# A list scheduler for the convolution phase of a conformer/RWKV-7 trunk, and a ring buffer tracked in two halves

### What does this kernel compute?

```python
def _conformer_conv(h, buf, w_pw1, b_pw1, w_dw, b_dw, ln_g, ln_b, w_pw2, b_pw2):
    u = h @ w_pw1 + b_pw1                                   # D_MODEL = 1024 -> 2048
    u = u[..., :D_MODEL] * jax.nn.sigmoid(u[..., D_MODEL:])
    full = jnp.concatenate([buf.astype(u.dtype), u], axis=1)
    c = lax.conv_general_dilated(full, w_dw[:, None, :], window_strides=(1,), padding='VALID',
        dimension_numbers=('NWC', 'WIO', 'NWC'), feature_group_count=D_MODEL) + b_dw   # 31 taps
    ...
    cn = (cf - mu) * lax.rsqrt(var + LN_EPS) * ln_g + ln_b
    out = jax.nn.silu(cn) @ w_pw2 + b_pw2
    return out, full[:, -CONV_BUF:]

def _trunk(...):
    for i in range(DEPTH):                                  # DEPTH = 2
        hn = _rmsnorm(h, norm_mix[i])
        ...                                                 # i = 0: convolution, i = 1: RWKV-7
        h = h + out
        h = h + _sqrelu_mlp(_rmsnorm(h, norm_mlp[i]), w_mlp_in[i], w_mlp_out[i])
```

### What does the change do?

The scheduler moves out of `rwkv` into a method, `P.schedule`, that takes one flat list and a duration for each engine; an instruction can bring its own duration. A unit now holds at most 64 TensorE instructions. The whole convolution phase, from its RMSNorm to the residual add, is recorded into a list and put in order by it. Arena 1 is reset at the start of the phase and no longer inside it. The two loads of a ring slot get a key each (`ring`, `ringg`) and a semaphore each, and only the gate matmuls read the second key.

```diff
+    def schedule(self, flat, DUR):
...
+            j = i + 1
+            if flat[i][0] == "pe":
+                while j < len(flat) and flat[j][0] == "pe" and j - i < 64:
+                    j += 1
+            d = 0.0
+            for op in flat[i:j]:
+                d += op[6] if (len(op) > 6 and op[6] is not None) else DUR[op[0]]
+            units.append((flat[i][0], flat[i:j], d))
...
+        for u in range(nU - 1, -1, -1):
+            m = 0.0
+            for v in succ[u]:
+                if cp[v] > m:
+                    m = cp[v]
+            cp[u] = m + units[u][2] + 0.6
...
+            start, pick, e = best
+            u = pick[2]
+            fin = start + units[u][2]
+            efree[e] = fin
+            order.append((start, u))
...
+        order.sort()
+        for _, u in order:
+            self.replay(units[u][1])
+        return max(efree.values())
...
     def ring_fill(dmas):
         s = rr["i"] % 2
         rr["i"] += 1
-        last = None
         for di, mk in enumerate(dmas):
             o, i = mk(ring[s])
-            wk = ("ring", s) if di == 0 else ("ringx", s, di, rr["i"])
-            last = P.add("pool", lambda e, o=o, i=i: e.dma_start(out=o, in_=i), writes=[wk], dsem=s)
-        if len(dmas) > 1:
-            r = P.reg[wk]
-            P.reg[("ring", s)] = [r[0], r[1], []]
+            wk = [("ring", s)] if di == 0 else [("ringg", s)]
+            if len(dmas) == 1:
+                wk = [("ring", s), ("ringg", s)]
+            P.add("pool", lambda e, o=o, i=i: e.dma_start(out=o, in_=i), writes=wk, dsem=s if di == 0 else 2 + s)
         return s
...
         if stage >= 2:
             AR2.reset()
+            AR1.reset()
+            P.defer = []
...
-                            reads=[("ring", slot), HN[k]], writes=[("ps", bb)])
+                            reads=[("ring", slot), ("ringg", slot), HN[k]], writes=[("ps", bb)])
...
-                    reads=["identb", "cT"], writes=[dk])
+                    reads=["identb", "cT"], writes=[dk], dur=4.5)
...
+            opsB = P.defer
+            P.defer = None
+            msB = P.schedule(opsB, {"pe": 0.16, "act": 0.5, "dve": 0.5, "pool": 0.9, "sp": 2.0})
```

More of the change, by code:

```diff
@@ L58, in fence @@
         self.pending[prefix] = list(best.values())
+    def schedule(self, flat, DUR):
+        import heapq
+        units = []
+        op2unit = []
+        i = 0
+        while i < len(flat):
+            j = i + 1
[6 more added lines that the diff above has]
+            units.append((flat[i][0], flat[i:j], d))
+            op2unit += [len(units) - 1] * (j - i)
+            i = j
+        nU = len(units)
+        udeps = [set() for _ in range(nU)]
+        reg_ = {}
+        for idx, op in enumerate(flat):
+            eng, reads, writes = op[0], op[2], op[3]
+            u = op2unit[idx]
+            for k in reads:
+                r = reg_.get(k)
+                if r is not None and r[0] is not None and r[0] != u:
+                    udeps[u].add(r[0])
+                if r is not None and isinstance(k, tuple) and k[0] == "ps":
+                    for x in r[1]:
+                        if x != u and units[x][0] != eng:
+                            udeps[u].add(x)
+            for k in writes:
+                r = reg_.get(k)
+                if r is not None:
+                    if r[0] is not None and r[0] != u:
+                        udeps[u].add(r[0])
+                    for x in r[1]:
+                        if x != u:
+                            udeps[u].add(x)
+            for k in reads:
+                reg_.setdefault(k, [None, []])[1].append(u)
+            for k in writes:
+                reg_[k] = [u, []]
+        succ = [[] for _ in range(nU)]
+        for u in range(nU):
+            for d in udeps[u]:
+                succ[d].append(u)
+        cp = [0.0] * nU
+        for u in range(nU - 1, -1, -1):
[4 more added lines that the diff above has]
+            cp[u] = m + units[u][2] + 0.6
+        ndep = [len(udeps[u]) for u in range(nU)]
+        ready_t = [0.0] * nU
+        heaps = {e: [] for e in ENGS}
+        for u in range(nU):
+            if ndep[u] == 0:
+                heapq.heappush(heaps[units[u][0]], (0.0, -cp[u], u))
+        efree = {e: 0.0 for e in ENGS}
+        order = []
+        done = 0
+        while done < nU:
+            best = None
+            for e in ENGS:
+                h = heaps[e]
+                if not h:
+                    continue
+                tfree = efree[e]
+                cands = []
+                while h and h[0][0] <= tfree:
+                    cands.append(heapq.heappop(h))
+                if cands:
+                    cands.sort(key=lambda x: (x[1], x[2]))
+                    pick = cands[0]
+                    for c in cands[1:]:
+                        heapq.heappush(h, c)
+                    start = tfree
+                else:
+                    pick = heapq.heappop(h)
+                    start = pick[0]
+                if best is None or start < best[0]:
+                    if best is not None:
+                        heapq.heappush(heaps[best[2]], best[1])
+                    best = (start, pick, e)
+                else:
+                    heapq.heappush(h, pick)
+            start, pick, e = best
[3 more added lines that the diff above has]
+            order.append((start, u))
+            done += 1
+            for v in succ[u]:
+                lat = 0.1 if units[v][0] == e else 0.6
+                if fin + lat > ready_t[v]:
+                    ready_t[v] = fin + lat
+                ndep[v] -= 1
+                if ndep[v] == 0:
+                    heapq.heappush(heaps[units[v][0]], (ready_t[v], -cp[v], v))
+        order.sort()
+        for _, u in order:
+            self.replay(units[u][1])
+        return max(efree.values())
@@ L60, in replay, with add @@
     def replay(self, ops):
-        for (eng, fn, reads, writes, dsem, final) in ops:
+        for op in ops:
+            eng, fn, reads, writes, dsem, final = op[:6]
             self.add(eng, fn, reads=reads, writes=writes, dsem=dsem, final=final)
-    def add(self, eng, fn, reads=(), writes=(), dsem=None, final=False):
+    def add(self, eng, fn, reads=(), writes=(), dsem=None, final=False, dur=None):
         if self.defer is not None:
-            self.defer.append((eng, fn, tuple(reads), tuple(writes), dsem, final))
+            self.defer.append((eng, fn, tuple(reads), tuple(writes), dsem, final, dur))
@@ L703, in rwkv @@
         for ti in range(NTI):
[L704 to L806, removed]
@@ L807, in rwkv @@
+            seq_ops += L1[ti] + L2[ti] + L3[ti]
+        ms = P.schedule(seq_ops, {"pe": 0.045, "act": 0.7, "dve": 0.7, "pool": 1.15, "sp": 2.0})
         if g == 0:
[L808 to L811, removed]
+            print("rwkv list schedule: est makespan us", ms)
         for sl_ in range(2):
@@ L1027, in build @@
             if g == 0:
-                AR1.reset()
                 scT = AR1.take([128, 8, 480], F32)
@@ L1130, in build @@
                         reads=[("ps", b), "hT", "cT"], writes=["hT"])
+            opsB = P.defer
+            P.defer = None
+            msB = P.schedule(opsB, {"pe": 0.16, "act": 0.5, "dve": 0.5, "pool": 0.9, "sp": 2.0})
+            if g == 0:
+                print("phase B list schedule: est makespan us", msB)
         def mlp(l):
```

### What does the profiler show before the change?

One profiled execution on the slowest core, in us unless ns is written; L12 is line 12 of the kernel. 1 busy time (PEld: TensorE's weight loads), 2 busy tenths in 40 slices (PEclk: granted clock), 3 DMA queues, 4 the chain that ended last, 5 costly groups with the idle time before them and its releaser, 6 DMA issues.

```text
span 4116.9 us, 90985 instructions; the slowest of 8 cores (4026.9 to 4116.9 us)
## 1 busy us (share of the span) xinstructions
PE 2713.6 (66%) x36704; PEld 1917.6 (47%) x36704; DVE 1956.2 (48%) x3032; ACT 1226.1 (30%) x2469; POOL 1118.7 (27%) x990
## 2 busy tenths in 40 slices
PE   5747946677205967679656675695757946676388
PEld 3424635666202534335455665363434635666255
DVE  3244138788244232342178786313243137887432
ACT  1132125455102121221154453202032034454221
POOL 1201045555130002100155554000210035655200
PEclk9878967677556978878767766796878966777598
DMA  2128260000016511264500000821218150000270
GB/s 61 21 49 126 39 94 3 3 3 3 9 64 112 84 55 21 31 90 75 87 7 3 3 3 9 128 40 57 31 24 138 25 93 3 3 3 3 45 123 29
DMA packets 140683, 184.96 MB, mean 45 GB/s; under 512 B 15930, under 2 KB 97210, under 8 KB 139727
## 3 DMA queue, kind: packets, MB, share of 16 engines
q0 software_dynamic: 129216, 147.86, 23.9%
q1 hardware_dynamic: 11055, 31.29, 2.3%
HBM read 313.29 MB, written 15.59 MB: 80 GB/s over the span
## 4 chain that ended last, share of the span: by engine, by line
PE 53%; DVE 16%; DMA 12%; ACT 7%; issue 7%; POOL 3%; SPq 2%; DVEq 0%; ACTq 0%; POOLq 0%
PE ps L1164 12%; PE ps L1152 9%; PE ps L409 7%; PE ps L400 7%; PE ps L1021 7%; DMA ring<-w_in 6%; DVE A L391 5%; DMA A<-w_v 3%; DVE A L332 3%; POOL A L391 3%; DVE A L1014 2%; PE ps L480 2%; ACT L394 2%; PE ps L988 2%; ACT A L394 1%
## 5 line engine op out<-in xcount | busy, mean ns | idle before, releaser
L1152 PE MATMUL ps<-A,ring 128*128 128x352 bf16 x3072 | 535.2, 339 | 120.4 <-DMA ring<-w_in 80.7
L409 PE MATMUL ps<-A 64*64 64x64 bf16 x12768 | 426.4, 218 | 175.6 <-DVE A L391 73.1
L391 DVE TENSOR_TENSOR A<-A 128x512 bf16<-128x512 f32 (+4 forms) x409 | 378.5, 937 | 297.7 <-DMA A<-swkv 92.3
L409 PEld LDWEIGHTS ps<-A 64*64 64x64 bf16 x12768 | 380.6, 132 | 210.1 <-issue 195.7
L1152 PEld LDWEIGHTS ps<-A,ring 128*128 128x128 bf16 x3072 | 318.4, 104 | 337.2 <-issue 147.4
L1164 PE MATMUL ps<-A 128*128 128x352 bf16 x3072 | 475.0, 319 | 0.0
L391 POOL TENSOR_TENSOR A<-A,cT 128x512 f32<-128x512 f32 x300 | 334.2, 1117 | 436.7 <-DVE A L391 377.6
L400 PE MATMUL ps<-A 128*128 128x64 bf16 x8448 | 353.6, 212 | 147.1 <-POOL A L391 31.1
L400 PEld LDWEIGHTS ps<-A 128*128 128x128 bf16 x8448 | 340.8, 111 | 155.7 <-issue 153.0
L1158 DVE TENSOR_TENSOR A<-ps,A 128x352 bf16<-128x352 f32 x384 | 201.5, 525 | 410.1 <-PE ps L1152 284.8
L1164 PEld LDWEIGHTS ps<-A 128*128 128x128 bf16 x3072 | 306.1, 100 | 168.0
(11 more groups left out here) (182 smaller groups left out, 3410.9 us busy)
## 6 DMA issues: line engine op xcount, KB each, us to landing
ring<-w_in POOLq DMA_DIRECT2D x48, 1024.0 KB, 13.8
A<-w_out POOLq DMA_DIRECT2D x48, 1024.0 KB, 18.6
ring<-w_pw POOLq DMA_DIRECT2D x24, 512.0 KB, 7.5
A<-xp SPq DMA_DIRECT2D x15, 512.0 KB, 4.1
y_p<-A SPq DMA_DIRECT2D x15, 512.0 KB, 2.7
ring<-w_pw POOLq DMA_DIRECT2D x6, 1024.0 KB, 10.4
A<-w_r POOLq DMA_DIRECT2D x3, 2048.0 KB, 16.6
A<-w_k POOLq DMA_DIRECT2D x3, 2048.0 KB, 28.4
```

The lines of the kernel that those rows point to most:

```text
L391: P.add(eng, lambda e: e.tensor_tensor(out=out, in0=in0, in1=in1, op=op), reads=reads, writes=writes)
L409: P.add("pe", lambda e, j=j, par=par, L=L, Rr=Rr, pi=pi: e.matmul(ps[b][par * 64:(par + 1) * 64, j * 64:(j + 1) * 64], lhsT=L[par * 64:(pa ...
L1152: P.add("pe", lambda e, k=k, W=W, f=f, t0=t0, m=m, b=b: e.matmul(ps[b][:, 0:m], lhsT=W[:, k, (f % 4) * 128:(f % 4) * 128 + 128], rhs=hnb[: ...
```

### What were the times without the change?

| | |
|---|---|
| median of 3 runs | 4101.45 us (4099.74 to 4237.88) |
| profiled execution | 4119.56 us |
| its span on the slowest core, core 1 | 4116.9 us (the cores: 4026.9 to 4116.9) |
| TensorE busy | 2713.6 us, 66% |
| VectorE busy | 1956.2 us, 48% |
| ScalarE busy | 1226.1 us, 30% |
| GpSimd busy | 1118.7 us, 27% |
| chain that ended last: tap matmuls (L1021) | 7% of the span |
| chain that ended last: diagonal matrices (L1014) | 2% |

### What did the forecast say?

The prediction took queue order, with no engine full, as the loop's limit. It summed 50 us (loop) and 6 us (normalisation) to 56 a group, 168 us over three groups, giving 3935 us, 8 times in 10 between 3880 and 4005.

### Did it help?

Faster: a run takes 5.4% less time than it did.

The changed kernel takes 3882.21 us in the median of 9 runs (3856.89 to 4010.76), the kernel before 4100.59 us in 10 runs beside it (4084.77 to 4257.01). The ratio is 0.946, with a 95% interval of 0.9423 to 0.9497: some 221 us are gone. (Some executions of every kernel here are slower by a few per cent at a lower granted clock; medians are over all executions, ratios compare the others alone.) The profiled execution of after took 3870.57 us, its span on core 1 is 3868.7 us.

What follows compares the result with a forecast made beforehand.

Steps and rivals of the forecast that it cites:

- The main cause: Channel-block loop of the convolution: queue order makes TensorE wait 5.75 us per block for diagonal matrices; moving work ahead hides it.
- The mis-sized term: Channel-block loop: at most 64 of 176 us can go in each group; 50 us taken as the gain.
- The clock: Loop's taps: with TensorE fed throughout, the clock should stay up, matmuls going from 178 to 149 ns each.
- Which move did it: Convolution loop: matrices need only a free buffer, next block's pointwise matmuls no tap; both can move ahead, hiding 5.75 us.
- The rest of the phase: Normalisation behind the loop, VectorE busy 25 of 38 us: overlap of its two tiles is worth some 6 us.
- sample tokens: Group 0's sample-token part, also inside the schedule: nothing large counted, as its transposes take banks behind the last block.
- RWKV: Recurrence: the cap of 64 matmuls in a unit cuts one 80-matmul run; put at zero, within 20 us either way.
- The way to no gain: Computed TensorE order: early pointwise matmuls or worse recurrence order add waits of about 50 us a group; about 4090 us.

### Why the direction was right and the gain undersized

The forecast was 3935 us; the kernel takes 3882.21, and 0.946 of 4100.59 us is 3879, one microsecond outside the stated range of 3880 to 4005. Direction and mechanism held; the step that failed is a size, the gain of the loop.

- **The main cause was seen.** The forecast said that TensorE's 5.75 us wait for the diagonal matrices of the taps, in each of 24 block passes, is a matter of the order of the queues. With the convolution phase alone put back into the order of its loops, and all else of the change kept, the kernel took 4072.18 us (0.9941 of before), and the loop over the channel blocks, from a group's first pointwise matmul to its last tap, its old 181.2 us. So some 197 of the 221 us (0.9941 less 0.946, of 4100.59) are that order.
- **The mis-sized term.** Of at most 64 us that the loop could lose in a group (176 us less 94 matmuls a block at 149 ns), the forecast took 50, "since the order rests on fixed durations and knows no DMA latency". The loop went from 181.2 to 116.4 us, 64.8 less: over three groups 44 us more than forecast. A part was there to be seen before: the 176 us were the length of a window that began some 10 us into the loop and ended after it, and not the loop's 181.2, so that up to 69 us could go. The rest is that nearly nothing had to be held back: pairs of blocks stand 28.1 us apart, which is 94 matmuls of 149.5 ns a block, and what is left above the bound is the slow start of a group, whose first 24 matmuls took 8.1 us where 24 take 3.6 later (group 1, core 1). The scheduler put the weights' issue at 1501.20 us, ahead of the build of the matrices at 1510.02, and the pointwise matmuls never waited for a DMA. The worry had a ground all the same: with only the build moved ahead by hand, the issue came behind a copy that the build held up, TensorE waited 30.1 us for weights, and the loop stayed at 144.9 us.
- **The clock.** The forecast counted on the taps going to 149 ns once TensorE is fed. Filler matmuls in the wait, in the old order, did just that: 62 taps in 9.44 us where they had taken 10.8 to 12.2, the loop at 165.1 us. So the 64.8 us are roughly 16 of clock and 48 of waiting, in each group. The Trainium skill, "TensorE: Matmul & The Clock Gate", section "Back-to-back issue gap", gives columns / 2.4 + 2.5 ns at the full clock for matmuls on their own, 149.2 ns for 352 columns, and says that this counts too much for wide matmuls in a stream with weight loads between them. The taps here are such a stream, and 124 in 18.55 us are 149.6 ns each: the formula agrees, and the shorter time does not show.
- **Which move did it.** The forecast named two, the build ahead of the gate product and the next block's pointwise products ahead of the taps. Either alone hides most of the wait: the build moved by hand brought the loop to 144.9 us (131.0 once a small copy was off GpSimd), and the scheduler, with the build still tied behind its gate product, to 122.1 us. For the loop the second is the stronger.
- **The rest of the phase.** Six us a group were forecast for the layer normalisation behind the loop; with the second pointwise product, groups 1 and 2 lost 6.5 and 6.4. Group 0 lost 15.2. The forecast counted nothing large for its sample tokens, since their transposes take banks behind the last block; but some of them now run ahead of that block's last 31 taps, and the normalisation's first matmul follows the last tap after 18.0 us and no longer after 26.4 (core 1). Which of the moves there saved this was not tried. The stage ahead of the loop grew by 8.4 us in all, which the forecast had not seen: VectorE builds two blocks' matrices before the RMSNorm's reciprocal (8.48 us from 1467.62), and the reciprocal starts only at 1476.03. With the build tied behind its gate product, this stage took 197.8 us in all, against 204.8 with the change and 196.4 before.
- **RWKV.** The forecast put the cap of 64 matmuls in a unit at zero, within 20 us. With the cap alone added, the kernel before took 4090.32 us, ratio 0.9944 (0.991 to 0.9977), and the three RWKV stages together 1937 us where they took 1958. The cap is worth about 21 us.
- **The way to no gain** (pointwise matmuls queued ahead of weights that have not landed, or a worse RWKV order, some 50 us a group) did not come about: no wait on the ring in the loop, and a shorter RWKV.

### What carries over to other kernels?

When no engine is full and one short wait stands in every pass of a loop, give the waiting engine the next pass's independent work first. Here the bound of the fed engine (count times its rate at the full clock) was a better estimate of the loop than a part of it; take less only where a row names what would still be late. When an instruction is moved ahead, look at what it slows on another engine and at what stands behind that in the other queue: here a 30-column copy held back the issue of the next weights. A scheduler's unit size is a parameter of its own: cutting one run of 80 matmuls at 64 took some 21 us off the RWKV stages.

### What did the runs show of the hardware?

- GpSimd's copy of 30 columns takes 0.21 us by itself and 4.13 to 4.33 us when VectorE builds the matrices (4.28 us) at that time; on ScalarE, beside the same build, it took 0.23 us. The Trainium skill, "SBUF — State Buffer", section "SBUF: two separate sides", tells of one port pair that VectorE and GpSimd lock in turn, each for a whole instruction, among other cases when VectorE's has two SBUF inputs, as the build has, and GpSimd's reads SBUF; the trace agrees: the copy of 4.13 us ended 0.07 us after the build. Here it reached TensorE as well, through the issue of weights that stood behind the copy in GpSimd's queue: 30.1 us of waiting in three groups, and none with the copy on ScalarE.
- TensorE's clock fell when it sat idle for 5.75 us in each block (granted 0.84 in the loop, 62 taps in 10.8 to 12.2 us on core 1), and not for the taps with 1.55 us of idle in each block (62 taps in 9.44 us). Matmuls whose results nobody reads, put into the longer wait, kept it at its upper level of 2.4 GHz (granted 0.98; taps at 9.44 us throughout in 20 of 24 loops) and made the kernel 1.1% faster (ratio 0.9889, 0.9822 to 0.9956), though it did more work.
